# Masks and decay sums made on the chip, norm rows spread by a product with ones, and another order of the work

### What is the reference?

```python
xn = rms_norm(x, norm_gain)                      # x is 256 x 1024
proj = xn @ w_in
(gla_q, gla_k, gla_v, gla_lr, gla_gate, nsa_q, nsa_kv, nsa_g, nsa_gate,
 mem_q, mem_gate, merge) = jnp.split(proj, ...)
log_a = log_sigmoid(gla_lr @ w_gla_alpha + b_gla_alpha) / 16.0
o = gla_chunked(gla_q * 128 ** -0.5, gla_k, gla_v, log_a)     # decays are sums of log_a
y_a = rms_norm(o, gla_out_norm) * silu(gla_gate)

q = rope(rms_norm(nsa_q, nsa_q_norm), positions)
k_c, k_s, k_w = (rope(rms_norm(kv[:, :, 2 * i], nsa_k_norm[i]), positions) for i in range(3))
kc, vc = nsa_compress(k_c, pe_cmp_k, w_cmp_k1, w_cmp_k2), nsa_compress(v_c, pe_cmp_v, w_cmp_v1, w_cmp_v2)
y_b = nsa_attention(q, kc, vc, k_s, v_s, k_w, v_w, sigmoid(nsa_g)) * silu(nsa_gate)   # causal

mk, mv = rms_norm(mem, mem_norm_gain) @ w_mem_kv  # in two halves; mk is normed
y_m = memory_attention(rms_norm(mem_q, mem_q_norm), mk, mv) * silu(mem_gate)

z = [y @ w for y, w in zip((y_a, y_b, y_m), w_branch)]
return x + (sum(sigmoid(g) * b for g, b in zip(merge, z))) @ w_out
```

### What does the change do?

- `causal` (128 x 256) is no longer loaded. GpSimd counts `key - row` once at the start and compares it with the core's first token, which it reads out of the core's mask.
- `decay_sums` (256 x 448) is no longer loaded. GpSimd makes it from counts, comparisons and two diagonal selections.
- The rotary frequencies and the norm gains are loaded as one row of 288 numbers. TensorE multiplies it by a column of ones, and VectorE copies the result out of PSUM.
- The order of the stream, of the small steps and of the small loads is another. The numbers and sizes of the pieces are the same.

```diff
--- before.py
+++ after.py
@@ -62,13 +62,13 @@
 SLOT = 1072
 
 STREAM = """
-    mgb*1 kv0*4 mgb*6 gqk*8 mgb*1 nq*6 kv12*1 nq*1 kv12*1 nq*1 cmp0*4 kv12*2 ng*1 kv12*1 ng*1 kv12*2 ng*1 kv12*1 ng*5
-    mg*8 mq*8 gg*8 cmp1*4 mga*8 mgm*6 mk*1 mgm*1 mk*1 mgm*1 gv*1 mk*1 gv*3 mk*1 gv*2 mk*1 gv*2 mk*1 zb*2 mk*1 zb*2 mk*1
-    zb*4 za*8 mv*8 zm*8 out*8
+    mq*1 gqk*4 mq*4 gqk*2 mq*2 gqk*2 mq*1 mgb*1 kv0*2 mgb*2 kv0*2 mgb*5 kv12*2 nq*2 kv12*1 nq*1 kv12*1 nq*5 ng*3 kv12*1
+    ng*1 kv12*3 ng*4 cmp0*4 mg*8 gg*8 cmp1*4 mga*8 gv*8 mk*1 mgm*3 mk*1 mgm*4 mk*1 mgm*1 za*4 mk*1 za*1 mk*2 za*1 mk*2
+    za*2 zb*8 mv*8 zm*8 out*8
 """
 
 
-LOADS = {"x0": 0, "x1": 0, "rope": 4, "mask": 29, "alpha": 61, "sums": 44, "w2": 34, "mem": 48}
+LOADS = {"x0": 0, "x1": 0, "rope": 1, "mask": 35, "alpha": 65, "w2": 54, "mem": 44}
 
 
 def read_stream(text):
@@ -90,32 +90,32 @@
 
 ORDER = {
     "pe": """
-        *1 xt_turn.0 xt_turn.1 xt_turn.2 xt_turn.3 *7 vc_turn.0 *1 vc_turn.1 *3 k_turn.kv0.0 k_turn.kv0.1 *12 gq_turn
-        *10 q_turn cmp_turn.0 *1 kc *1 cs *2 cs_turn *18 k_turn.kv12.0 ng_turn k_turn.kv12.1 *2 s.0 s.1 *2 p_turn.0 s.2
-        pv.0 p_turn.1 s.3 pv.1 p_turn.2 *2 pv.2 p_turn.3 *2 pv.3 *1 mq_turn *7 mt_turn.0 mt_turn.1 alpha.0 alpha.1
-        mt_turn.2 *1 mt_turn.3 *2 decay.0 decay.1 decay.2 decay.3 *3 cmp_turn.1 *2 vc *1 own_att.0 o_cmp own_att.1 *5
-        yb_turn att *2 mixed.a.0 mixed.a.1 *18 ya_turn *11 mk_sum.0 *3 mk_sum.1 *1 ms *2 mp_turn *1 mixed.m.0 mixed.m.1
+        *1 spread xt_turn.0 xt_turn.1 xt_turn.2 xt_turn.3 *17 gq_turn mq_turn *8 vc_turn.0 vc_turn.1 *3 k_turn.kv0.0
+        k_turn.kv0.1 *15 q_turn *16 cmp_turn.0 k_turn.kv12.0 ng_turn *1 k_turn.kv12.1 kc *1 cs s.0 s.1 *1 cs_turn *1
+        p_turn.0 *1 s.2 pv.0 p_turn.1 s.3 pv.1 p_turn.2 *1 pv.2 p_turn.3 *1 pv.3 *5 mt_turn.0 alpha.0 alpha.1 mt_turn.1
+        *2 mt_turn.2 mt_turn.3 decay.0 decay.1 decay.2 decay.3 *4 cmp_turn.1 *2 own_att.0 vc *1 own_att.1 *1 o_cmp *1
+        att *1 yb_turn mixed.a.0 mixed.a.1 *9 ya_turn *25 mk_sum.0 *2 mk_sum.1 *1 ms *2 mp_turn *1 mixed.m.0 mixed.m.1
         *8 ym_turn *8 acc_turn *8 out_turn
 """,
     "act": """
-        x_stat.0 x_stat.1 xt_out.0 xt_out.2 sincos square.kv0.0 square.kv0.1 rstd.kv0.0 vc_turned.0 rstd.kv0.1
-        vc_turned.1 gk_out gate_exp.mgb gq_out square.q rstd.q cmp_out.0 q_turned cmp_gelu.0 cs_exp mem_rstd
-        square.kv12.0 rstd.kv12.0 square.kv12.1 gates_exp gate_exp.ng rstd.kv12.1 gate_exp.mg k_turned.0 k_turned.1
-        s_exp.0 s_exp.1 s_exp.2 s_exp.3 mq_rstd gate_exp.gg lr_out mt_out.0 alpha_log.0 alpha_log.1 mt_out.2 decay_exp.0
-        decay_exp.1 decay_exp.2 decay_exp.3 cmp_out.1 cmp_gelu.1 gate_exp.mga gate_exp.mgm go_rstd mk_copy mk_square.0
+        x_stat.0 x_stat.1 xt_out.0 sincos xt_out.2 gk_out mq_rstd gq_out square.kv0.0 square.kv0.1 rstd.kv0.0
+        vc_turned.0 rstd.kv0.1 vc_turned.1 gate_exp.mgb square.q mem_rstd rstd.q q_turned square.kv12.0 rstd.kv12.0
+        gates_exp gate_exp.ng square.kv12.1 cmp_out.0 rstd.kv12.1 cmp_gelu.0 k_turned.0 k_turned.1 cs_exp s_exp.0
+        s_exp.1 gate_exp.mg s_exp.2 s_exp.3 lr_out gate_exp.gg mt_out.0 alpha_log.0 alpha_log.1 mt_out.2 decay_exp.0
+        decay_exp.1 decay_exp.2 decay_exp.3 cmp_out.1 cmp_gelu.1 gate_exp.mga go_rstd gate_exp.mgm mk_copy mk_square.0
         mk_square.1 mk_rstd.0 mk_rstd.1 ms_exp ym_out acc_out out_copy
 """,
     "dve": """
-        x_norm.0 x_norm.1 xt_out.1 xt_out.3 angles rope.kv0.0 rope.kv0.1 finish.kv0.0 finish.kv0.1 k_low.0 k_low.1
-        gk_low gq_low gk_own masks_copy rope.q finish.q kc_out cs_max cs_sum cs_turned mem_norm.0 mem_norm.1 rope.kv12.0
-        finish.kv12.0 rope.kv12.1 gate_out.ng finish.kv12.1 gate_out.mg ng_out s_max.0 s_max.1 p_turned.0 s_max.2
-        p_turned.1 s_max.3 p_turned.2 p_turned.3 mq_scale mq_out gate_out.gg mt_out.1 alpha_min.0 alpha_min.1
-        log_decay.0 mt_out.3 log_decay.1 past_k vc_out own_take.0 o_out own_take.1 yb_out att_out mixed_gain.a.0
-        mixed_gain.a.1 go_out ya_out mk_low ms_max mp_turned mix.a mix.b mixed_gain.m.0 mixed_gain.m.1 mo_out mix.m
+        x_norm.0 x_norm.1 spread_out angles xt_out.1 xt_out.3 gk_low mq_scale gq_low mq_out rope.kv0.0 rope.kv0.1
+        finish.kv0.0 finish.kv0.1 k_low.0 gk_own k_low.1 rope.q finish.q mem_norm.0 mem_norm.1 rope.kv12.0 finish.kv12.0
+        gate_out.ng rope.kv12.1 finish.kv12.1 ng_out kc_out cs_max s_max.0 cs_sum s_max.1 cs_turned p_turned.0
+        gate_out.mg s_max.2 p_turned.1 s_max.3 p_turned.2 p_turned.3 gate_out.gg alpha_min.0 alpha_min.1 mt_out.1
+        log_decay.0 log_decay.1 mt_out.3 past_k own_take.0 vc_out own_take.1 o_out att_out yb_out mixed_gain.a.0
+        mixed_gain.a.1 go_out ya_out mk_low mix.a ms_max mp_turned mix.b mixed_gain.m.0 mixed_gain.m.1 mo_out mix.m
         final
 """,
     "pool": """
-        rope_tables cmp_blocks.1 cmp_blocks.0 level_k level_q
+        rope_tables cmp_blocks.1 past_table level_table cmp_blocks.0 causal_table level_k level_q
 """,
 }
 
...
         ident_b = sb("ident_b", [P, P], BF16)
         ones = sb("ones", [P, P])
         masks = sb("masks", [P, NMASK])
-        causal = result[:, :, :].rearrange("p c s -> p (c s)")
+        ahead = result[:, :, :].rearrange("p c s -> p (c s)")
+        place = sb("place", [P, 16])
+        core_first, row_first, past, mine, row = (place[:, a:b] for a, b in ((8, 9), (9, 11), (11, 13), (13, 15),
+                                                                             (15, 16)))
         causal_b, cmask_b = sb("causal_b", [P, SEQ], BF16), sb("cmask_b", [P, NP_], BF16)
         eps, half_pi, ln_scale = sb("eps", [P, 1]), sb("half_pi", [P, 1]), sb("ln_scale", [P, 2])
         vect = sb("vect", [P, 54])
         gain, mgain, gla_gain = vect[:, 0:8], vect[:, 8:16], vect[:, 20:22]
         mqk_gain = sb("mqk_gain", [P, 2])
-        qk_norm = sb("qk_norm", [P, 4, HD])
-        inv, pos_i = sb("inv", [P, HALF]), sb("pos_i", [P, NT + 1], I32)
+        norms = sb("norms", [P, HALF + 4 * HD])
+        inv, qk_norm = norms[:, 0:HALF], norms[:, HALF:].rearrange("p (v d) -> p v d", v=4)
+        norm_row = loga[0:1, 0, 0:HALF + 4 * HD]
+        pos_i = sb("pos_i", [P, NT + 1], I32)
         NPOS = NT + 1
         n_rope, n_ang = 7 * HD, 4 * NPOS * HALF
         tables = gexp[:, :, :].rearrange("p h n -> p (h n)")
...
                 sp.dma_start(pos_i[:, 0:NT], io["positions"][0].rearrange("(t p) -> p t", p=P),
                              allow_slow_non_contiguous=True).then_inc(rope_in, 16)
                 sp.dma_start(pos_i[:, NT:], io["own_positions"].unsqueeze(1)).then_inc(rope_in, 16)
-                sp.dma_start(inv[:, :], io["rope_inv"].partition_broadcast(P)).then_inc(rope_in, 16)
-                sp.dma_start(qk_norm[:, 0, :], io["nsa_q_norm"][0].partition_broadcast(P)).then_inc(rope_in, 16)
-                sp.dma_start(qk_norm[:, 1:4, :], io["nsa_k_norm"][0].partition_broadcast(P)).then_inc(rope_in, 16)
+                sp.dma_start(norm_row[:, 0:HALF], io["rope_inv"].unsqueeze(0)).then_inc(rope_in, 16)
+                sp.dma_start(norm_row[:, HALF:HALF + HD], io["nsa_q_norm"]).then_inc(rope_in, 16)
+                sp.dma_start(norm_row[:, HALF + HD:].rearrange("p (v d) -> p v d", v=3), io["nsa_k_norm"]
+                             ).then_inc(rope_in, 16)
 
             def mask_load():
                 sp.dma_start(masks[:, :], io["masks"]).then_inc(mask_in, 16)
-                sp.dma_start(causal, io["causal"]).then_inc(mask_in, 16)
 
             def w2_load():
                 for kind, name in enumerate(("w_cmp_k2", "w_cmp_v2")):
@@ -578,14 +586,11 @@
                 sp.dma_start(neg_row, io["not_past"]).then_inc(alpha_in, 16)
                 sp.dma_start(pick[:, :], io["pick"]).then_inc(alpha_in, 16)
 
-            def sums_load():
-                sp.dma_start(sums[:, :, :], io["decay_sums"].rearrange("(t p) n -> p t n", p=P)).then_inc(sums_in, 16)
-
             def mem_load():
                 sp.dma_start(memx[:, :, :], io["mem"][0].rearrange("(t p) n -> p t n", p=P)).then_inc(mem_in, 16)
 
             loads = {"x0": lambda: x_load(0), "x1": lambda: x_load(1), "rope": rope_load, "mask": mask_load,
-                     "w2": w2_load, "alpha": alpha_load, "sums": sums_load, "mem": mem_load}
+                     "w2": w2_load, "alpha": alpha_load, "mem": mem_load}
 
             sp.dma_start(xot[:, :, :], io["x_own"]).then_inc(xot_in, 16)
             sp.dma_start(vec[:, :], io["vectors"]).then_inc(vec_in, 16)
...
                 turn(ring("xt_turn", g), [xtok[:, t, (2 * g + k) * P:(2 * g + k + 1) * P]
                                           for k in range(2) for t in range(NT)]).then_inc(xt_turn_done.sem, 1)
 
+            def spread():
+
+                pe.wait_ge(rope_in, 16 * 5)
+                pe.wait_ge(consts, 2)
+                ring_free("spread")
+                pe.matmul(ring("spread")[:, 0:HALF + 4 * HD], ones[0:1, :], norm_row, start=True, stop=True
```

(96 more changed lines are left out.)

### What did one profiled run look like?

One profiled execution on the slowest core, in us unless ns is written; L12 is line 12 of the kernel. 1 busy time (PEld: TensorE's weight loads), 2 busy tenths in 40 slices (PEclk: granted clock), 3 DMA queues, 4 the chain that ended last, 5 costly groups with the idle time before them and its releaser, 6 DMA issues.

```text
span 266.7 us, 4366 instructions; the slowest of 8 cores (262.4 to 266.7 us)
## 1 busy us (share of the span) xinstructions
PE 223.5 (84%) x1824; PEld 131.7 (49%) x1824; DVE 59.0 (22%) x129; ACT 57.3 (21%) x134; POOL 21.2 (8%) x34
## 2 busy tenths in 40 slices
PE   1399999959999995599999998899878778778654
PEld 1164466723645442156645655687565555345311
DVE  2222430014301005615404236420000101033100
ACT  3423510020132007334306342200101003310100
POOL 3004188000000000000000032000000000000000
PEclk9999999997999999569998899989979999999985
DMA  4999999999999999999999999999999999999960
GB/s 123 291 259 318 330 323 324 326 291 323 254 307 330 331 320 329 329 320 334 318 329 285 314 330 320 342 324 341 328 329 335 335 336 300 331 325 329 339 251 27
DMA packets 27733, 81.54 MB, mean 306 GB/s; under 512 B 3803, under 2 KB 8754, under 8 KB 27715
## 3 DMA queue, kind: packets, MB, share of 16 engines
q1 hardware_dynamic: 27715, 81.27, 94.8%
HBM read 81.13 MB, written 0.13 MB: 305 GB/s over the span
## 4 chain that ended last, share of the span: by engine, by line
DMA 54%; PE 34%; SPq 6%; DVE 2%; issue 1%; ACT 1%; DVEq 0%; ACTq 0%
DMA raw<-in_w_in 30%; DMA raw<-in_w_mem_kv 14%; PE ps L690 10%; DMA raw<-in_w_out 6%; PE ps L661 6%; PE ps L695 5%; DMA raw<-in_w_branch 5%; PE ps L701 3%; SPq L551 3%; PE ps L620 2%; PE ps L758 1%; PE ps L965 1%; SPq L553 1%; PE ps L761 1%; PE ps L791 1%
## 5 line engine op out<-in xcount | busy, mean ns | idle before, releaser
L661 PE MATMUL ps<-raw,xo 128*32 128x256 f32 x512 | 39.9, 408 | 14.5 <-DMA raw<-in_w_in 14.4
L695 PE MATMUL ps<-xt,raw 128*128 128x256 f32 x128 | 31.3, 400 | 6.9 <-DMA raw<-in_w_mem_kv 6.9
L690 PE MATMUL ps<-raw,xt 128*128 128x512 f32 x64 | 30.9, 629 | 1.6 <-DMA raw<-in_w_in 1.6
L695 PEld LDWEIGHTS ps<-xt,raw 128*128 128x128 f32 x128 | 24.8, 199 | 13.8 <-issue 10.3
L661 PEld LDWEIGHTS ps<-raw,xo 128*32 128x32 f32 x512 | 13.2, 112 | 32.4 <-issue 14.7
L690 PEld LDWEIGHTS ps<-raw,xt 128*128 128x128 f32 x64 | 12.2, 200 | 15.6 <-issue 15.5
L679 PE MATMUL ps<-xt,raw 128*128 128x256 f32 x64 | 16.0, 392 | 0.0
L685 PE MATMUL ps<-raw,xt 128*128 128x512 f32 x32 | 13.9, 592 | 0.0
L679 PEld LDWEIGHTS ps<-xt,raw 128*128 128x128 f32 x64 | 11.5, 189 | 2.8 <-issue 1.6
L993 ACT ACT_TABLE_LOAD x6 | 7.7, 1283 | 18.5 <-DVE csc L1408 7.0
L1599 POOL TENSOR_TENSOR share_b<-share_c,vect 64x480 f32<-64x480 f32 x8 | 10.9, 1366 | 7.0 <-ACT share_c L1061 6.4
(11 more groups left out here) (236 smaller groups left out, 254.6 us busy)
## 6 DMA issues: line engine op xcount, KB each, us to landing
raw<-in_w_in SPq DMA_DIRECT2D x76, 512.0 KB, 19.2
raw<-in_w_branch SPq DMA_DIRECT2D x24, 512.0 KB, 13.4
raw<-in_w_mem_kv SPq DMA_DIRECT2D x8, 1024.0 KB, 20.9
raw<-in_w_in SPq DMA_DIRECT2D x8, 536.0 KB, 16.7
raw<-in_w_in SPq DMA_DIRECT2D x8, 520.0 KB, 19.0
raw<-in_w_out SPq DMA_DIRECT2D x8, 512.0 KB, 13.7
raw<-in_w_cmp_k SPq DMA_DIRECT2D x4, 512.0 KB, 15.3
raw<-in_w_cmp_v SPq DMA_DIRECT2D x4, 512.0 KB, 17.3
```

The costliest lines, as they stand in the source:

```text
L661: ins = pe.matmul(bank[j * TO:(j + 1) * TO, 0:OC], st, w[:, c + j * OC:c + (j + 1) * OC], start=first, stop=last, skip_group_check=True)
L690: ins = pe.matmul(tall_bank(6 * t + b), xt[:, s, t * P:(t + 1) * P], w[:, b * NCOL:(b + 1) * NCOL], start=first, stop=last)
L695: ins = pe.matmul(o, w[:, m * P:(m + 1) * P], xt[:, s, :], start=first and m % 2 == 0, stop=last, skip_group_check=True)
```

### How long did it take before?

| | before |
|---|---|
| time, median of 2 | 269.88 us (269.25 to 270.51) |
| profiled execution: its time, and its slowest core's span | 268.87 us, 266.7 us |
| spans of the eight cores | 262.4 to 266.7 us |
| granted TensorE clock, mean of a core | 0.934 to 0.962 |
| busy: TensorE products, VectorE, ScalarE, GpSimd | 223.5, 59.0, 57.3, 21.2 us |
| moved by DMA, mean rate | 81.54 MB, 306 GB/s |
| packets: all, under 512 B, under 2 KB | 27,733, 3,803, 8,754 |
| loads of the frequencies, the query's norm, the keys' norms | 16, 32, 96 KB |

### Did it help?

Change in run time: -1.7%.

The kernel after takes 0.9827 of the time of the kernel before (95% interval 0.9787 to 0.9867). On the 269.53 us that the kernel before took in the same comparison (median of 17), that is 264.9 us, or 4.7 us less. In more than half of its own executions some pairs of cores had a lower clock than the others, which took the median of all 18 to 269.12 us; the ratio leaves out the executions that this clearly slowed.

What follows compares the result with a forecast made beforehand. The prediction took the stream of weights to bound the kernel. It summed 2.2 us for bytes, 1 us for early small packets and 1 us for the order to 4.2 us, giving 265.7 us, with a range of 260.5 to 269.5 us.

Steps and rivals of the forecast that it cites:

- The stream of weights bounds the kernel: Whole kernel: the weight stream sets the time; last chain 54% DMA, 34% TensorE; HBM gave 81.13 MB at 305 GB/s.
- The bytes of the tables: Decay sums (448 KB) and causal mask (128 KB) leave the stream; with norm rows 0.74 MB at 328 GB/s, 2.2 us.
- the new work of GpSimd is off the path: GpSimd idles in the three stretches shown, and its tables are needed much later than they can be made; no cost counted.
- The early small packets, 1 us: From 10 to 20 us: broadcast's small packets hold the stream to 269 GB/s, not 328; 1 of 1.8 us lost returns.
- The order, 1 us: From 70 to 80 us: 292 GB/s with TensorE busy, 1.1 us lost; new order may win or move it; 1 us counted.

### Why was the prediction right in its sum, and wrong in one term and in one reason?

The prediction was 265.7 us (260.5 to 269.5), from 2.2 us for 0.74 MB that no longer pass the stream, 1 us for small packets early on, and 1 us for the order. The measured time is 264.9 us, 4.7 us less than before where 4.2 were forecast. The sum was right, and one of its three terms was not there.

**The main cause is that 0.74 MB and three broadcasting transfers left the stream of weights; the order has no part in it.** With everything made on the chip but the old order kept, the kernel took 264.48 us against 269.16, a ratio of 0.984, the same as the whole change (0.983). With the new order and the old loads it took 269.09 us, a ratio of 1.000 (0.997 to 1.003).

**The stream of weights bounds the kernel: right.** On the slowest core after the change the DMA engines are busy for 0.97 or more of their time in each stretch of 20 us from 20 to 240 us (1.00 from 10 to 20 us), and the mean rate is 306 GB/s before and 307 after. The tables alone, 0.59 MB less, brought a gain near what their bytes take at the rate of the stream. The Trainium skill, HBM Reference, Specifications (TRN2), gives about 358 GB/s effective for a core; the undisturbed stretches of these traces show 320 to 341 on the mean core.

**The bytes of the tables: right.** Mask and sums are 0.59 MB, 1.8 us at 328 GB/s. GpSimd making them, alone, gained 2.2 us (1.4 to 3.0). That the new work of GpSimd is off the path was also right: the table of sums is ready at 75.9 us and read at 150.2 us, and the mask at 82.8 and 122.4 us.

**The early small packets, 1 us: the size was about right, the reason not borne out.** The step said that the broadcast norm rows slow the early stream because they come in small packets. The norm rows alone, loaded once and spread by a product, gained 2.2 us (1.5 to 3.0), of which their bytes explain 0.45; 1.75 us (1.0 to 2.6) are left for the early stream. From 10 to 20 us the cores moved 290 GB/s instead of 262, 0.28 MB more, or 0.85 us; to 30 us it is 0.33 MB, 1.0 us. With the bytes that makes 1.45 us, at the lower end of the interval; the other 0.8 us no trace accounts for. With the same bytes in one load of 128 packets of 1,152 bytes the stretch was as fast (290). The time of that kernel does not settle the matter: over all executions it was 0.999 (0.996 to 1.001) of the time before; in three with no core below a clock of 0.92 it was 1.4 us less, and in nine with cores at 0.84 to 0.86 it was the same. Small packets do not seem to blame: three loads with the packet sizes of the broadcast, out of a tensor in which the row stands 128 times, moved as much (277 GB/s) as one load did on the same chip (277, with the tables made on the chip as well). Nor was the asking for the transfers: taken off SyncE's queue, it let the weights be asked for 3.4 us earlier, and the kernel took 1.001 (0.999 to 1.004) of its time. What remains is that the broadcast reads one row 128 times; that was not shown. The Trainium skill, DMA: Bandwidth & Descriptors, Rules for kernel authors, says that spreading transfers over several issuing engines brings no bandwidth and only saves the asking; the run agrees. The Trainium skill, in the same page under Why small descriptors are slow (HBM only), puts a fixed cost on every packet; no difference between 384 and 128 packets was to be seen here.

**The order, 1 us: wrong.** The new order with the loads of the kernel before took 1.000 (0.997 to 1.003) of its time. The step that failed is the reading of a slow stretch as one that an order could win. From 70 to 80 us the kernel before moved 292 GB/s with TensorE busy throughout, and the prediction counted 1 us for the order against that loss of 1.1 us, though it allowed that the loss might only move. Had slots come late, the DMA engines would have had less to do, but they were busy for 1.00 of that stretch (0.99 from 60 to 80 us on the mean of the eight cores); what they moved was slower to move. The packets of the kernel before, on its slowest core, by the DMA view of 60 to 80 us:

```profile
DMA packets 3538, 5.89 MB, mean 294 GB/s; under 512 B 741, under 2 KB 2621, under 8 KB 3536
```

and of 100 to 120 us:

```profile
DMA packets 1841, 6.52 MB, mean 326 GB/s; under 512 B 228, under 2 KB 259, under 8 KB 1838
```

The packets of the kernel after, on its slowest core, from 60 to 80 us:

```profile
DMA packets 1852, 6.37 MB, mean 319 GB/s; under 512 B 331, under 2 KB 331, under 8 KB 1851
```

and from 100 to 120 us:

```profile
DMA packets 2763, 5.92 MB, mean 296 GB/s; under 512 B 453, under 2 KB 1633, under 8 KB 2761
```

The low rate goes with the packets under 2 KB. They are mostly those of `w_cmp_k`, the first weights of the compressed blocks, of which each row is 1 KB. These pieces were asked for between 49 and 61 us before and between 83 and 98 us after. The hole went with them: on the mean of eight cores 305 and 327 GB/s in the two stretches became 320 and 303. (From 100 to 120 us after, the DMA engines were busy for 0.97 of the time on the slowest core and 0.99 on the mean, so a small part of that hole can be late slots.) The new order with the old loads shows the same 320 and 303, and no gain. Against the kernel before it moved 0.20 MB more up to 30 us and 0.31 MB more from 60 to 80 us, and 0.06 and 0.48 MB less in the two stretches of 20 us that follow, so nothing was left. The pieces of `w_cmp_v`, in rows of 1 KB too, land in both kernels between about 130 and 150 us, and there too the mean core falls: from 329 GB/s (120 to 130 us) to 301 (140 to 150 us) before, and from 326 (120 to 130 us) to 311 (130 to 140 us) after. That the packets make the hole is read from the traces; no run changed them. What the traces show is that the order gains early and from 60 to 80 us and gives it back by 120 us.

**That the sum came out so close is in part luck.** The order gave 0 us instead of 1. The norm rows gave 2.2 us (1.5 to 3.0) where 1.45 were counted, bytes included, and the tables 2.2 (1.4 to 3.0) where 1.8 were; both excesses are within the error or at its edge. The two parts make 4.4 us by the product of their ratios, and the whole change measured 4.7, both close to the 4.2 of the forecast, but by another road.

### What carries over to other kernels?

In a kernel that one stream of weights bounds, count bytes: here every 0.33 MB that a spare engine could make was worth about 1 us, however small it looks beside 80 MB. Norm rows broadcast by transfers early in the stream cost 2.2 us (1.5 to 3.0), where their bytes are worth 0.45; loading such a row once and spreading it by a product with ones won that back. Before reordering to fill a slow stretch, look at what is moved in it: if the DMA engines are busy and the packets small there, the hole may travel with them, as it did here. A chain that turns from DMA to TensorE is no sign of a gain: the new order alone turned it and gained nothing.

### What was not expected of the hardware?

- Asking for the broadcast took 1.21 and 1.66 us in SyncE's queue and 0.46 and 0.54 us in ScalarE's, for the same two transfers. So the long times are not the least that the instruction takes; what they wait for in SyncE's queue no row shows.
- The broadcast kept the stream slow also while it was busy: DMA share 0.92 and 262 GB/s on the mean core from 10 to 20 us before, 0.96 and 290 with the norm rows by a product. The rate while busy rose from 285 to 302 GB/s (each number is the rate divided by the share). The cores also fell apart: single cores moved 201 to 297 GB/s in that stretch before, and 270 to 311 with the norm rows by a product.
- Of three chips, one took 273.69 us for the kernel before where the others took 269.16 and 268.98. A ratio against the same chip's kernel before held across them (0.984 on the first with all made on the chip, 0.986 on the slow one with one load in place of the product); a time would not have.
